# The Fourier transform moved into the attention stage of a hybrid encoder block, with two smaller changes of order

## The edit

Block D goes. Its work is spread over A and B, and F starts with less to load.

**In A.** ScalarE's squares now write into `xn` itself (which waits for the transposes of two tiles before); its root (Ln, Exp) stands behind the copy to `hT`. VectorE's loop is now: variance of t+1, eviction of v of t-1, `xn` of t+1, tables, evictions. The phase tables are made here, six VectorE instructions in each of t = 3 to 14, and ScalarE takes their sines in four pairs (t = 6, 9, 12, 15) ahead of the copy to `hT`; SP stores the result to DRAM (`mb_s`, 4 times 512 KB) among the x loads. `G` is made at t = 0. The storage is borrowed: K of head 0 lies where `Wout` will be, K of head 1 where x tiles 0 to 3 of F will be, the phases in the late part of `VA`.

```diff
+                        if 10 <= t < 22 and t % 3 == 1:
+                            c = (t - 10) // 3
+                            e.wait_ge(s_MB, 2 * c + 2)
+                            e.dma_start(out=mb_s[:, c * 2048:(c + 1) * 2048], in_=MBst).then_inc(s_mbst, 16)
...
+                    e.wait_ge(s_mbst, 64)
+                    e.memset(VA[:, 16:NT, :, 128:129], 1.0).then_inc(s_ones, 1)
...
+                            if t == 0:
+                                e.wait_ge(s_sin, 2)
+                                e.wait_ge(s_wfs, 16)
+                                for g in range(4):
+                                    for ri in range(2):
+                                        c0 = (512 if g < 2 else 1536) + g % 2 * 256 + ri * 128
+                                        ins = e.matmul(p8[:, c0:c0 + 128], lhsT=WC[:, ri * 128:(ri + 1) * 128], rhs=wfs[:, g, :], start=True, stop=True)
+                                ins.then_inc(s_gp, 1)
...
-                    statistics(0)
+                        if t >= 2:
+                            e.wait_ge(s_tr, t - 1)
+                        e.activation(out=xn[t % 2][:], in_=xt[t % NX][:], func=AF.Square, accum_out=ssq[:, c:c + 1]).then_inc(s_sq, 1)
+
+                    def root(t):
+                        c = t % 4
+                        e.activation(out=ssq[:, c:c + 1], in_=ssq[:, c:c + 1], func=AF.Ln)._wait_ge(s_var, t + 1).then_inc(s_ln, 1)
+                        e.activation(out=ssq[:, c:c + 1], in_=ssq[:, c:c + 1], func=AF.Exp, scale=-0.5)._wait_ge(s_ln, t + 1).then_inc(s_rstd, 1)
+
+                    square(0)
...
+                            if 6 <= t < 18 and t % 3 == 0:
+                                c = t // 3 - 2
+                                for i in range(2):
+                                    e.wait_ge(s_ph, 2 * c + i + 1)
+                                    if c >= 1 and i == 0:
+                                        e.wait_ge(s_mbst, 16 * c)
+                                    e.activation(out=MBst[:, i * 1024:(i + 1) * 1024], in_=PH[i].rearrange("p b n -> p (b n)"), func=AF.Sin, scale=SC4096, bias=nbias[:, 0:1]).then_inc(s_MB, 1)
                             if sp < NSP:
                                 e.wait_ge(s_tr, t + 1)
                                 if tt == 0 and sp >= 2:
                                     e.wait_ge(s_proj, 12 * (sp - 1))
                                 e.activation(out=hT[sp % 2][:, :, tt * 128:(tt + 1) * 128], in_=pt.rearrange("p (k n) -> p k n", k=KC), func=AF.Copy).then_inc(s_hT, 1)
+                            if 1 <= t and t + 1 < NT:
+                                root(t + 1)
```

VectorE's `phases` and loop:

```diff
+                    def phases(t):
+                        for o in range(6 * (t - 3), 6 * (t - 2)):
+                            c, i = divmod(o, 9)
+                            if i == 0:
+                                if c == 0:
+                                    e.wait_ge(s_sin, 2)
+                                if c >= 2:
+                                    e.wait_ge(s_MB, c - 1)
+                            if i < 8:
+                                e.scalar_tensor_tensor(out=PH[c % 2][:, i, :], in0=kp, scalar=row[:, 8 * c + i:8 * c + i + 1], in1=offt, op0=ALU.mult, op1=ALU.add).then_inc(s_phs, 1)
+                            else:
+                                e.wait_ge(s_phs, 11 + 8 * (c + 1))
+                                e.tensor_single_scalar(out=PH[c % 2], in_=PH[c % 2], scalar=4095, op=ALU.bitwise_and).then_inc(s_ph, 1)
...
                             if t + 1 < NT:
+                                variance(t + 1)
+                            if 1 <= t < NT:
+                                values(t - 1)
+                            if t + 1 < NT:
                                 scaled(t + 1)
+                            if t == 0:
+                                transform_preparations()
+                                e.wait_ge(s_gp, 1)
+                                for i in range(2):
+                                    e.tensor_scalar(out=G[:, 2 * i:2 * i + 2, :].rearrange("p g n -> p (g n)"), in0=p8[:, 512 + 1024 * i:1024 + 1024 * i], scalar1=FT_NORM, scalar2=None, op0=ALU.mult).then_inc(s_G, 1)
                             if sp < NSP:
                                 position_tables(t)
+                            if 3 <= t < 15:
+                                phases(t)
```

```diff
+                def uses_of(n):
+                    if n < 22:
+                        u = [(s0, "z", 3 * n + i) for i, s0 in enumerate((5, 13, 22)) if 3 * n + i < 64]
+                        u += [(s0, "y", 3 * n + i) for i, s0 in enumerate((9, 16, 26)) if 3 * n + i < 64]
+                    elif n < 30:
+                        u = [(s0, "t", 4 * (n - 22) + i) for i, s0 in enumerate((5, 10, 15, 23))]
+                    else:
+                        u = []
+                    if n >= 1:
+                        u.append((19, "turn", n - 1))
+                    return sorted(u)
+
+                uses = [uses_of(n) for n in range(len(blocks))]
...
                     e.dma_start(out=wcv[:, 0:3, :], in_=wconv_d.rearrange("t (c p) -> p t c", p=128), allow_slow_non_contiguous=True).then_inc(s_wcv, 16)
                     e.dma_start(out=wcv[:, 3, :], in_=bconv_d.rearrange("(c p) -> p c", p=128), allow_slow_non_contiguous=True).then_inc(s_wcv, 16)
-                    for n in range(2, NBK):
-                        e.wait_ge(s_qk, NT * (n - 1))
-                        load_q(e, n)
+                    for a in range(2):
+                        e.dma_start(out=mix[:, 2 + a, :], in_=mb_s[:, a * 4096:(a + 1) * 4096]).then_inc(s_mbl, 16)
...
+                    for n in range(NBK):
+                        if 1 <= n < NBK - 1:
+                            e.wait_ge(s_qk, NT * n)
+                            load_q(e, n + 1)
+                        for _, kind, u in uses[n]:
+                            if kind == "y":
+                                e.wait_ge(s_yev, u + 1)
+                                e.dma_start(out=y_s[u, :, :], in_=Yb[u % 3][:]).then_inc(s_yst[u % 3], 16)
+                        if n == 21:
+                            for i in range(3):
+                                e.wait_ge(s_yst[i], 16 * len(range(i, 64, 3)))
+                            load_y2(0)
+                            load_y2(1)
```

On TensorE, and on ScalarE:

```diff
+                    def step_y(n, b):
+                        if b == 0:
+                            e.wait_ge(s_mbl, 32)
+                        e.matmul(bank(n, 3), lhsT=MB[:, b // 32, b % 32, :], rhs=Zb[b % 2][:], start=True, stop=True).then_inc(s_y, 1)
...
-                        if kt == 20 and n >= 1:
-                            turn(n - 1)
+                        for i, (s0, kind, u) in enumerate(uses[n]):
+                            if s0 == kt:
+                                if i >= 1:
+                                    e.wait_ge(*use_evicted(*uses[n][i - 1][1:]))
+                                elif n >= 1:
+                                    e.wait_ge(s_oev, 3 * n)
+                                if kind == "z":
+                                    step_z(n, u)
+                                elif kind == "y":
+                                    step_y(n, u)
+                                elif kind == "t":
+                                    step_t(n, u)
+                                else:
+                                    turn(u)
...
-                    e.wait_ge(s_lam, 4)
-                    e.activation(out=lams[:, 2:4], in_=lams[:, 0:2], func=AF.Exp).then_inc(s_lame, 1)
                     for si, (n, h, r, kt) in enumerate(steps):
                         ps = pa if si % 2 == 0 else pb
+                        if si == 26:
+                            e.activation(out=lams[:, 2:4], in_=lams[:, 0:2], func=AF.Exp)._wait_ge(s_lam, 4).then_inc(s_lame, 1)
```

VectorE's evictions in a block (`evict` copies z to `Zb`, y to `Yb`, t to `mix`, each behind its semaphore):

```diff
                             combine(n - 1)
+                            if rest[0][1] != "turn":
+                                evict(n, *rest[0][1:])
+                                rest = rest[1:]
                             if n + 1 < NBK:
                                 e.wait_ge(s_qk, NT * n)
                                 bias_q(e, n + 1)
                             normalize(n - 1)
+                        for i, (_, kind, u) in enumerate(rest):
+                            evict(n, kind, u)
+                            if n == 0 and i == 3:
+                                lambda_products()
```

```diff
                 e.dma_start(out=gffn[:], in_=gffn_d.partition_broadcast(128)).then_inc(s_gf, 16)
-                load_x(2)
-                load_x(3)
                 load_x(4)
                 e.wait_ge(s_wupc, 16 * 2 * KC)
                 load_wup(0)
                 load_wup(1)
                 load_wup(2)
-                e.dma_start(out=gfin[:], in_=gfin_d.partition_broadcast(128)).then_inc(s_gf, 16)
+                e.wait_ge(s_wdnc, 16 * 11)
+                for i in range(0, NCH, 11):
```

(38 more changed lines are left out.)

398 lines of the change are left out of this document (172 added, 226 removed).

## The program it belongs to

```python
h = rmsnorm(x, g_mix[l])
z = h @ w_in[l]                      # q, k, v and u, 512 columns each
lam = (jnp.exp(jnp.sum(lambda_q1 * lambda_k1))
       - jnp.exp(jnp.sum(lambda_q2 * lambda_k2)) + lambda_init)
o_da = diff_attention(q, k, v, lam, slopes)      # softmax(c=0) - lam * softmax(c=1)
o_da = rmsnorm(o_da, g_subln[l], SUBLN_EPS) * (1.0 - lambda_init)
f = jnp.fft.fft2(u, axes=(positions, group channels), norm="ortho").real
o_ft = einsum('bsgc,gcd->bsgd', f, w_ft)
x = x + concat([o_da, o_ft]) @ w_out[l]
h = rmsnorm(x, g_ffn[l])
up = centred_dwconv(h @ w_up[l], w_conv[l], b_conv[l])
x = x + (silu(gate) * val) @ w_down[l]
y = rmsnorm(x, g_final)
```

## Baseline

| | us |
|---|---|
| median of 3 runs (lowest, highest) | 2539.49 (2532.38, 2563.87) |
| profiled execution, its own time | 2535.49 |
| its span, first to last instruction, slowest core | 2534.0 |
| spans of the 8 cores | 2517.3 to 2534.0 |

### Profiler output for the unedited kernel

The page is one execution under the profiler, slowest core; times in us unless marked ns, Lnnn a source line. Parts: engine busy times, 40 slices in busy tenths (PEclk is TensorE's granted clock), DMA queues, the critical chain, the costliest instruction groups (busy, mean ns, idle before and its releaser), DMA issues. The chain is left out here.

```text
span 2534.0 us, 50757 instructions; the slowest of 8 cores (2517.3 to 2534.0 us)
## 1 busy us (share of the span) xinstructions
PE 2331.6 (92%) x20476; PEld 1631.6 (64%) x20752; DVE 1208.4 (48%) x1864; ACT 1619.3 (64%) x2012; POOL 337.0 (13%) x333
## 2 busy tenths in 40 slices
PE   4999799999999999999856489999999999999998
PEld 2444477777777777777634267676858585858585
DVE  3665122223322222223275557575848484848484
ACT  3444399999999999999845544343535252525352
POOL 2000000000100000000000022131313131313131
PEclk9999899999999999999968589999999999999999
DMA  8222322222232111100065623333424151515241
GB/s 165 84 85 76 24 33 33 32 36 34 33 37 33 27 27 26 27 22 10 2 181 146 160 92 109 125 117 110 141 95 156 66 176 51 184 67 171 71 150 50
DMA packets 142887, 206.75 MB, mean 82 GB/s; under 512 B 77200, under 2 KB 102416, under 8 KB 141456
## 3 DMA queue, kind: packets, MB, share of 16 engines
q1 hardware_dynamic: 91600, 179.89, 22.9%
q0 software_dynamic: 51056, 23.60, 7.8%
HBM read 197.68 MB, written 46.66 MB: 96 GB/s over the span
## 5 line engine op out<-in xcount | busy, mean ns | idle before, releaser
L482 ACT ACTIVATE Eb<-p 128x1024 bf16<-128x1024 f32 x1024 | 953.3, 1074 | 6.8 <-PE p L433 2.9
L452 PEld LDWEIGHTS p<-VA,Eb 128*128 128x128 bf16 x8192 | 546.7, 98 | 229.0 <-issue 10.0
L452 PE MATMUL p<-VA,Eb 128*128 128x129 bf16 x8192 | 641.8, 221 | 4.4 <-ACT Eb L482 0.3
L926 PE MATMUL p<-mixT,wup 128*128 128x257 bf16 x5632 | 624.7, 273 | 12.3 <-DMA wup<-wup_s 6.5
L926 PEld LDWEIGHTS p<-mixT,wup 128*128 128x128 bf16 x5632 | 544.8, 97 | 92.6 <-issue 14.3
L962 ACT ACTIVATE tgv<-p,wcv 128x512 f32<-128x512 f32 x352 | 273.3, 776 | 251.7 <-PE p L926 251.7
L901 PE MATMUL p<-Wdn,aT 128*128 128x512 bf16 x1376 | 306.5, 379 | 1.7
L1017 DVE SCALAR_TENSOR_TENSOR tgv<-p,wcv,tgv 128x512 f32<-128x512 f32 x352 | 264.1, 750 | 91.4 <-ACT tgv L962 91.4
L874 POOL TENSOR_TENSOR aT<-tgv 128x512 bf16<-128x512 f32 x176 | 223.7, 1271 | 421.8 <-DVE tgv L1018 421.8
L1018 DVE SCALAR_TENSOR_TENSOR tgv<-p,wcv,tgv 128x512 f32<-128x512 f32 x352 | 264.4, 751 | 12.5
L427 PE MATMUL p<-QB,KT 128*128 128x512 bf16 x819 | 252.3, 382 | 5.8 <-ACT Eb L482 0.2
(11 more groups left out here) (141 smaller groups left out, 1704.5 us busy)
## 6 DMA issues: line engine op xcount, KB each, us to landing
wup<-wup_s SPq DMA_DIRECT2D x176, 512.0 KB, 3.5
xt<-x SPq DMA_DIRECT2D x32, 512.0 KB, 3.9
x<-x SPq DMA_DIRECT2D x32, 512.0 KB, 4.5
y<-x SPq DMA_DIRECT2D x32, 512.0 KB, 2.6
wup_s<-w_up POOLq DMA_DIRECT2D x16, 704.0 KB, 8.0
QB<-q_s SPq DMA_DIRECT2D x128, 64.0 KB, 2.2
y_s<-Yb SPq DMA_DIRECT2D x64, 128.0 KB, 1.7
Y<-y_s SPq DMA_DIRECT2D x16, 512.0 KB, 13.7
```

The lines of the kernel that those rows point to most:

```text
L452: ins = e.matmul(bank(n, g)[:, k * 129:(k + 1) * 129], lhsT=Eb[:, si % NE, c, j * 128:(j + 1) * 128], rhs=VA[:, kt, h, :], start=(kt == 0 ...
L482: ins = e.activation(out=Eb[:, si % NE, :, :].rearrange("p c n -> p (c n)"), in_=ps[:, 0:1024], func=AF.Exp, scale=0.125)
L926: ins = e.matmul(pp[:, 255 + half * 257:512 + half * 257], lhsT=wup[n % NW][:, gv, kc, :], rhs=mixT[:, kc, col:col + 257], start=(kc == 0) ...
```

## Expected

Attention was taken to run at ScalarE's 0.92 us a step with TensorE 0.03 behind, the Fourier stage to have gaps on every engine. -155.7 + 64 + 19 + 14 - 10.8 = -69.5, from 2535.5 to 2466 us; range 2420 to 2500.

## Timing with the edit

The edit saved 3.6% of the run time.

The changed kernel takes 2447.88 us (median of 4 runs) against 2537.65 for the kernel before in the same rounds: a ratio of 0.9638, 95% interval 0.9588 to 0.9689. The ratio leaves out one of the four runs (2620.81), in which four of the cores ran at a lower clock. The forecast was 2466, so the sign and the range were right; between the profiled executions the gain is 87.5 us, 18 more than the 69.5 forecast. The profiled execution's slowest core, 5, spans 2446.5 us. The cores of the two profiled executions differ by 17 (before) and 14 (after), so stages are compared by the mean over all eight cores. Their borders are read from each core's trace: first v product, first score, 15th exponential, last exponential, first output product of F, first up product, end.

The account below looks back on a forecast made before the run.

Parts of the forecast that it names:

- Stage D, -155.7: Fourier stage removed, first to last instruction: 155.7 us saved, with F starting where D started.
- Attention, +64: Steady part of attention: z, y and t groups add 71 us on TensorE, less 7 of room, so 64.
- the price of a t group, 0.43: Attention: a t group is 8 of 24 matmuls taking 1.28 us, so 0.43 each, 32 times.
- TensorE's room: Attention: spare TensorE time that hides added work, 0.2 to 0.25 us a block, 7 in 30 blocks.
- The 32.4 for blocks with z and y: Attention after the first hold: a block with z and y groups takes about 32.4 us, 31.5 with t.
- z's price: Attention: a z with its y costs 0.90 us against 0.43 for columns, the rest from draining at tiling changes.
- Start, +19: Start of attention: first y waits for the MB table queued behind wcv, 15th exponential at 330.6 against 311.5 us.
- Projection, +14: Projection: about 10 us from late xn behind the sines, 2.4 q stores, 0.7 last v eviction, 1 w_ft load.
- F's start, -10.8: Start of stage F: the second residual no longer waits for gfin, 10.8 us saved; Wdn ahead of wup costs nothing.
- The rest of F: Stage F after its prologue, from the first up product to the end: no change, 0.
- The first rival: Start of attention: table comes in time, -16 instead of +19, total 2431 us; chance 0.13.
- The second: Rival in attention: added work better hidden, attention pays 23 and not 64, total 2425 us; chance 0.08.

Follow-up runs that it names:

- the doubled t: Changed kernel with z's matmuls issued twice in blocks 0 to 10, y's in 11 to 21, t's in 22 to 29; t blocks 31.45 us against 30.51.
- the columns side by side: Changed kernel with u laid out group by group, so z's stationary columns lie in a row; blocks 1 to 10 take 31.45 us against 32.32.
- the whole array: Changed kernel with z's matmuls over the whole array, not two column halves; blocks take 31.52 us with eight matmuls, 30.85 with four.
- the table first: Changed kernel with the two MB loads issued ahead of the lambda vectors and wcv; 2426.47 us, ratio 0.9576.
- lambda early: Changed kernel with the lambda part alone undone, exponential and products first in attention again; 2457.21 us in one execution.
- the last two: Changed kernel with q stores first, sines moved behind the root, u by group, MB in four parts: ratio 0.9447; then wcv's loads in block 30, MB parts earlier: 0.9421.

## Looking back

### Why the prediction was right, and where not

**Stage D, -155.7: -157.0.** Right.

**Attention, +64: +54.7. The step that failed is the price of a t group, 0.43.** It was read from the earlier trace rows "at full clock", but only the z and y rows there were. The stretch around the t row, kernel before:

```profile
1381.30:1382.80 1.50, 1.44 (x24) 1.29 (x24) 0.36 (x1) 0.80 (x1) 0.00 (x0) 0.50 0.98 202
```

Its granted clock is 0.50, the lower of the two levels, after 11.22 idle. Half of 0.43 is 0.21, and the doubled t measured 0.23. Of this TensorE's room swallowed 0.09, so blocks with t take 30.51 and not 31.5: 8 us of the 9 missing. The 32.4 for blocks with z and y came out (32.32), but by luck: z and y measured 0.76 and 0.22, 2.94 for three pairs against the 2.70 forecast, and since a block grew by 2.37, TensorE's room took 0.57 and not 0.2 to 0.25. The two errors cancel.

**The reason given for z's price was wrong in size.** The prediction gave the drain, which the Trainium skill, TensorEngine Tiling (Array Packing), section "Key Properties", states, all that a z and y cost above their columns, 0.52. A z takes 0.76: 0.10 more ahead of it and 0.66. With the columns side by side it takes 0.45, of which 0.21 are columns. So 0.31 was the stride, and 0.24 is left for the tiling, the drain among it. No run has both the columns side by side and the whole array; over the whole array, at 64 bytes, a z of eight matmuls is 0.27 cheaper ((32.32 - 31.52)/3), and AV ahead of it takes 0.45 again. The Trainium skill, SBUF — State Buffer, section "Door 1: The DMA port swizzle", says that an access that crosses into another 16-byte line pays for it; z's columns lay 128 bytes apart, and loads at 216 against 109 ns agree, though no step between 2 and 64 bytes was tried.

**Start, +19: +16.7.** Right in place and cause: the hold (31.5 on core 5) by the queue behind b_conv, lambda worth nothing behind it (shown by the runs with the table first and lambda early).

**Projection, +14: +13.1.** The sum was right by luck, as its parts were not. Ten were to come from `xn` late behind the sines, 2.4 from the q stores. The stores carried nearly all: putting them ahead of the loads gave 9.7 back with the sines where they were. 3.0 came ahead of the first v product, where 1 was forecast; TensorE waits 5.14 for `w_in` there (14.71 in the kernel before, which has no `G` to make meanwhile), and what made it late was not tried.

**F's start, -10.8: -10.1.** Right in sum, one part unforeseen: with x tiles 0 to 3 out of its queue `gfin` comes earlier anyway (where it is awaited, the second residual stands 14.0 behind the first output product, and 20.4 in the earlier trace rows), and not waiting for it is worth only 3.5 of the ten. `Wdn` ahead of the fourth `wup` cost nothing, as forecast.

**The rest of F, -2.6.** The kernels with the same F lie between 1047.5 and 1050.4, so this is within the spread between runs.

Together the stages give -85.2 against the forecast -69.5. The first rival (table in time) didn't happen; the run with the table first (Exp 15 13.1 under the kernel before, where the rival had 16) and the last two show that it was to be had. The second didn't either: attention pays 54.7, not 23.

### What to carry to other kernels

Before a duration is taken from a trace, read the granted clock of that very row: a row behind a wait can cost twice what it will cost in a busy stage. A queue with a strict order passes lateness on: look at what stands behind a load that waits (q stores behind x, `MB` behind b_conv) before blaming the engine that computes. When a small matmul costs more than its columns, look at how its stationary tile lies in memory before the tiling.

### What was not expected of the hardware

- Weight loads of 64 columns: 216 ns with the columns 128 bytes apart, 109 side by side. Over the whole array with 128 columns 64 bytes apart 148 to 162, against 98 side by side.
- VectorE reads PSUM with a stride of 256 bytes and writes runs of 16 bytes in 688 ns, as fast as in a row (689); t's eviction writes single 2-byte elements 128 bytes apart and takes 2465.
- Two transfers of 22528 single elements together held SP for 27.8 us, and beside a cast of GpSimd's the transfer engines were 0.95 busy; meanwhile TensorE stood still for up to 9.1 with no releaser in the trace. With these transfers elsewhere the holds were nearly gone.
- The traces give a lead on what TensorE waited for in those holds: its own instructions. In all six (four with the table first, one each in the last two runs) it starts again 1.2 to 1.6 us after a packet of 16 KB of the instruction queue q8 has landed. On the core with the hold of 9.1 that packet lands at 319.08 and the one before it at 286.16; later in attention such packets come 11 us apart. No run tests it, so the way stays open.
